# Two attentions: three buffers for turned groups, value products two steps behind, one accumulator bank

## What was changed

The banks for turned groups and the buffers of their parts go from two to three. TensorE multiplies a group one step later, after the turns of the group two steps ahead, so each loop has one more step. The accumulator has one bank instead of two; to free it, VectorE's sum of a finished head comes first in its step, ahead of the scores, and TensorE waits for that sum before the next head's first products. In attention A the second map's first tile lies in a row buffer that is free at that time, which makes room for the third buffer. The diff, attention A (attention B changes in the same way):

```diff
+DEEP = 3
...
-        p_parts = sb("p_parts", [P, 2, 2, 512], F32R)
+        p_parts = sb("p_parts", [P, DEEP, 2, 512], F32R)
...
-        s_ps, t_ps, acc = ps("s", [P, 2, 1024]), ps("t", [P, 2, 512]), ps("acc", [P, 2, 2, OWN])
+        s_ps, t_ps, acc = ps("s", [P, 2, 1024]), ps("t", [P, DEEP, 512]), ps("acc", [P, 2, OWN])
...
-        DELAY, STEPS = JOBS + LAG_A, JOBS * HA + NG_ + LAG_A
+        DELAY, STEPS = JOBS + LAG_A, JOBS * HA + NG_ + LAG_A + 1
...
                 def high(h, g):
                     n = NG_ * h + g
                     act.wait_ge(S["t_done"], n + 1)
-                    if n >= 2:
-                        act.wait_ge(S["pv_done"], n - 1)
-                    a.activation(p_parts[:, n % 2, HI, :], t_ps[:, n % 2, :], ACT.Copy).then_inc(S["p_high"], 1)
+                    if n >= DEEP:
+                        act.wait_ge(S["pv_done"], n - DEEP + 1)
+                    a.activation(p_parts[:, n % DEEP, HI, :], t_ps[:, n % DEEP, :], ACT.Copy).then_inc(S["p_high"], 1)
...
                 for n in range(STEPS):
+                    if DELAY + NG_ < n < DELAY + NG_ * HA and (n - DELAY) % NG_ == 1:
+                        take((n - DELAY) // NG_ - 1)
                     if n < JOBS * HA:
                         scores(*divmod(n, JOBS))
-                    if n >= DELAY:
+                    if DELAY <= n < DELAY + NG_ * HA:
                         low(*divmod(n - DELAY, NG_))
                     if n >= JOBS and n % JOBS == LAG_A - 2 and n // JOBS <= HA:
                         difference(n // JOBS - 1)
-                    if n >= DELAY + NG_ and (n - DELAY) % NG_ == 0:
-                        take((n - DELAY) // NG_ - 1)
                 take(HA - 1)
...
                     if g == 0:
                         pe.wait_ge(v_in[h % 2], 32 * (h // 2 + 1))
-                        if h >= 2:
-                            pe.wait_ge(S["taken"], h - 1)
+                        if h:
+                            pe.wait_ge(S["taken"], h)
...
                 for n in range(STEPS):
                     if n + 1 < JOBS * HA:
                         scores(*divmod(n + 1, JOBS))
-                    if DELAY <= n + 1 < STEPS:
+                    if DELAY <= n + 1 < DELAY + NG_ * HA:
                         turn(*divmod(n + 1 - DELAY, NG_))
-                    if n >= DELAY:
-                        values(*divmod(n - DELAY, NG_))
+                    if n > DELAY:
+                        values(*divmod(n - DELAY - 1, NG_))
```

More of the change, by code:

```diff
@@ L1344, in attention_a @@
         q, dist = queries(k), shaped(k.x_room, (2, PIECE))
-        e0, e1 = sb("e0", [P, 2, WIDE]), sb("e1", [P, WIDE])
+        e0, e1 = sb("e0", [P, 2, WIDE]), [k.row_room, sb("e1", [P, SEQ])]
+        second = lambda qt, k0, wide: e1[qt][:, k0:k0 + wide]
         v_parts = [[sb(f"v_hi{i}", [P, TILES, DVA], F32R), sb(f"v_lo{i}", [P, TILES, DVA], F32R)] for i in range(2)]
-        p_parts = sb("p_parts", [P, 2, 2, 512], F32R)
+        p_parts = sb("p_parts", [P, DEEP, 2, 512], F32R)
         top, sums, recips, mixed = sb("top", [P, 2, 2 * NP_]), sb("sums", [P, 2, 2, NP_]), sb("recips", [P, OT]), sb("mixed", [P, OT])
-        s_ps, t_ps, acc = ps("s", [P, 2, 1024]), ps("t", [P, 2, 512]), ps("acc", [P, 2, 2, OWN])
+        s_ps, t_ps, acc = ps("s", [P, 2, 1024]), ps("t", [P, DEEP, 512]), ps("acc", [P, 2, OWN])
         S = sems(sem, "s_done top_done min_done exp_done recip_done step ready t_done p_high p_low pv_done taken")
@@ L1385, in exponentials @@
                     qt, k0, wide = PIECES[p]
-                    e = (e0[:, h % 2, :], e1[:])[m][:, SPAN[qt] + k0:SPAN[qt] + k0 + wide]
+                    e = second(qt, k0, wide) if m else e0[:, h % 2, SPAN[qt] + k0:SPAN[qt] + k0 + wide]
                     act.wait_ge(S["min_done"], 2 * h + m + 1) if qt else act.wait_ge(S["top_done"], JOBS * h + NP_ * m + 1)
@@ L1409, in _ @@
                         exponentials((n - 1) // JOBS, *order[(n - 1) % JOBS])
-                    if n >= DELAY + NG_ and (n - DELAY) % NG_ == 0:
+                    if n >= DELAY + NG_ and (n - DELAY) % NG_ == 1:
                         next_values((n - DELAY) // NG_ - 1)
@@ L1426, in scores @@
                         dve.wait_ge(S["t_done"], NG_ * (h - 2) + TURNED_BY[qt])
-                    dst = (e0[:, h % 2, :], e1[:])[m][:, SPAN[qt] + k0:SPAN[qt] + k0 + wide]
+                    dst = second(qt, k0, wide) if m else e0[:, h % 2, SPAN[qt] + k0:SPAN[qt] + k0 + wide]
                     v.tensor_tensor_reduce(dst, s_ps[:, n % 2, :], dist[:, DIST_OF[p], :], -SLOPES[h], -NEG, ALU.add, ALU.min,
@@ L1448, in difference @@
                         p = e0[:, h % 2, cols]
-                        v.scalar_tensor_tensor(p, e1[:, cols], mixed[:, qt:qt + 1], p, ALU.mult, ALU.add).then_inc(S["ready"], 1)
+                        v.scalar_tensor_tensor(p, second(qt, k0, wide), mixed[:, qt:qt + 1], p, ALU.mult, ALU.add).then_inc(S["ready"], 1)
                 def low(h, g):
@@ L1453, in low @@
                     dve.wait_ge(S["p_high"], n + 1)
-                    v.tensor_tensor(p_parts[:, n % 2, LO, :], t_ps[:, n % 2, :], p_parts[:, n % 2, HI, :].bitcast(F32), ALU.subtract).then_inc(S["p_low"], 1)
+                    v.tensor_tensor(p_parts[:, n % DEEP, LO, :], t_ps[:, n % DEEP, :], p_parts[:, n % DEEP, HI, :].bitcast(F32), ALU.subtract).then_inc(S["p_low"], 1)
                 def take(h):
                     dve.wait_ge(S["pv_done"], NG_ * (h + 1))
-                    v.reduce_sum(k.oT[:, h, 0:OWN], acc[:, h % 2, :, :].rearrange("p s q -> p q s"), AX.X).then_inc(S["taken"], 1)
+                    v.reduce_sum(k.oT[:, h, 0:OWN], acc[:].rearrange("p s q -> p q s"), AX.X).then_inc(S["taken"], 1)
                 dve.wait_ge(k.dist_in, 16)
                 for n in range(STEPS):
+                    if DELAY + NG_ < n < DELAY + NG_ * HA and (n - DELAY) % NG_ == 1:
+                        take((n - DELAY) // NG_ - 1)
                     if n < JOBS * HA:
                         scores(*divmod(n, JOBS))
-                    if n >= DELAY:
+                    if DELAY <= n < DELAY + NG_ * HA:
                         low(*divmod(n - DELAY, NG_))
@@ L1488, in turn @@
                     pe.wait_ge(S["ready"], NP_ * h + (NP_ - 1 if g < TURNED_BY[0] else NP_))
-                    if n >= 2:
-                        pe.wait_ge(S["p_low"], n - 1)
-                    turn_group(k, pe, t_ps[:, n % 2, :], e0[:, h % 2, :], g).then_inc(S["t_done"], 1)
+                    if n >= DEEP:
+                        pe.wait_ge(S["p_low"], n - DEEP + 1)
+                    turn_group(k, pe, t_ps[:, n % DEEP, :], e0[:, h % 2, :], g).then_inc(S["t_done"], 1)
                 def values(h, g):
@@ L1501, in values @@
                     for kt, cols, rows in group_products(g):
-                        out, both = acc[:, h % 2, :, rows], p_parts[:, n % 2, :, cols]
+                        out, both = acc[:, :, rows], p_parts[:, n % DEEP, :, cols]
                         mm(out, v_hi[:, kt, :], both, start=kt == 0, stop=False, skip_group_check=True)
@@ L1567, in attention_b @@
         JOBS = NP_
-        DELAY, STEPS = NG_ + LAG_B, NG_ * (HB + 1) + LAG_B
+        DELAY, STEPS = NG_ + LAG_B, NG_ * (HB + 1) + LAG_B + 1
         def load_v(eng, h):
@@ L1633, in _ @@
                 for n in range(STEPS):
-                    if n >= DELAY:
+                    if DELAY <= n < DELAY + NG_ * HB:
                         high(*divmod(n - DELAY, NG_))
@@ L1638, in _ @@
                         exponentials(h, EXP_STEPS.index(g))
-                    if n >= DELAY + NG_ and (n - DELAY) % NG_ == 1:
+                    if n >= DELAY + NG_ and (n - DELAY) % NG_ == 2:
                         shifted((n - DELAY) // NG_ - 1)
@@ L1674, in low @@
                     dve.wait_ge(S["p_high"], n + 1)
-                    v.tensor_tensor(p_parts[:, n % 2, LO, :], t_ps[:, n % 2, :], p_parts[:, n % 2, HI, :].bitcast(F32), ALU.subtract).then_inc(S["p_low"], 1)
+                    v.tensor_tensor(p_parts[:, n % DEEP, LO, :], t_ps[:, n % DEEP, :], p_parts[:, n % DEEP, HI, :].bitcast(F32), ALU.subtract).then_inc(S["p_low"], 1)
                 def summed(h):
                     dve.wait_ge(S["pv_done"], NG_ * (h + 1))
-                    v.reduce_sum(o_sum[:, h % 2, :], acc[:, h % 2, :, :].rearrange("p s q -> p q s"), AX.X).then_inc(S["summed"], 1)
+                    v.reduce_sum(o_sum[:, h % 2, :], acc[:].rearrange("p s q -> p q s"), AX.X).then_inc(S["summed"], 1)
                 def place(h):
@@ L1688, in _ @@
                     h, g = divmod(n, NG_)
+                    if DELAY + NG_ < n < DELAY + NG_ * HB and (n - DELAY) % NG_ == 1:
+                        summed((n - DELAY) // NG_ - 1)
                     if h < HB and g in SCORE_STEPS:
@@ L1693, in _ @@
                         v.tensor_scalar(index[:], pages[:], float(PG), page_row[:], ALU.mult, ALU.add).then_inc(S["indexed"], 1)
-                    if n >= DELAY:
```

(23 more changed lines are left out.)

## The computation

```python
def _diff_attn(q, k, v, q_pos, k_pos, slopes, lam):          # attention A: 4 heads, 2 maps, values 128 wide
    s = jnp.einsum('bqmhd,bkmhd->bmhqk', q, k) * (DH_A ** -0.5)
    dist = (q_pos[:, None] - k_pos[None, :]).astype(jnp.float32)
    s = jnp.where(dist >= 0, s - slopes[:, None, None] * dist, NEG_INF)
    p = jax.nn.softmax(s, axis=-1)
    p = p[:, 0] - lam * p[:, 1]
    return jnp.einsum('bhqk,bkhd->bqhd', p, v)

def _forgetting_attn(q, k, v, F_q, F_k, q_pos, k_pos):       # attention B: 8 heads, values 64 wide
    s = jnp.einsum('bqhd,bkhd->bhqk', q, k) * (DH_B ** -0.5)
    s = s + F_q[..., :, None] - F_k[..., None, :]            # (axes swapped to heads first)
    s = jnp.where(q_pos[:, None] >= k_pos[None, :], s, NEG_INF)
    p = jax.nn.softmax(s, axis=-1)
    return jnp.einsum('bhqk,bkhd->bqhd', p, v)
```

## Where the time went without the edit

| | before |
|---|---|
| median of three runs | 957.79 us |
| profiled execution | 961.68 us; span of its slowest core 959.9 us |
| busy share of the span | TensorE 84%, VectorE 58%, ScalarE 36%, GpSimd 20% |
| sums of attention A's accumulators, start | 467.82, 486.97, 504.92, 514.05 us |
| sums of attention B's accumulators, start (three of eight) | 786.61, 798.48, 810.33 us |
| 775 to 840 us (attention B), 65 us: busy | TensorE 57.17, VectorE 46.64, ScalarE 39.88 us; granted clock 1.00 |
| 468 to 500 us (attention A), 32 us: busy | TensorE 25.27, VectorE 25.06, ScalarE 17.92 us; granted clock 0.93 |

### One profiled run, no edit

The page is one execution under the profiler, slowest core; times in us unless marked ns, Lnnn a source line. Parts: engine busy times, 40 slices in busy tenths (PEclk is TensorE's granted clock), DMA queues, the critical chain, the costliest instruction groups (busy, mean ns, idle before and its releaser), DMA issues. The chain is left out here.

```text
span 959.9 us, 11862 instructions; the slowest of 8 cores (938.6 to 959.9 us)
## 1 busy us (share of the span) xinstructions
PE 806.9 (84%) x4541; PEld 656.2 (68%) x4541; DVE 560.8 (58%) x896; ACT 343.6 (36%) x566; POOL 189.4 (20%) x162
## 2 busy tenths in 40 slices
PE   2588788649999999977867999999995688868798
PEld 0155788625877777865656699999984477653498
DVE  0377443035755567648886477666664467764574
ACT  2155444134323233325544322222223266634031
POOL 0122111114422223220003232222221322000200
PEclk9698799968999999997987999999998799978799
DMA  8984498192735655259542033333313555422641
GB/s 260 246 259 98 99 236 179 42 236 73 220 99 173 182 162 159 91 159 232 168 132 86 25 97 96 94 94 94 94 50 122 162 147 155 113 80 111 185 169 46
DMA packets 107629, 132.58 MB, mean 138 GB/s; under 512 B 7032, under 2 KB 82568, under 8 KB 106396
## 3 DMA queue, kind: packets, MB, share of 16 engines
q1 hardware_dynamic: 83764, 113.70, 42.0%
q10 hardware_dynamic: 21248, 10.71, 4.1%
q0 software_dynamic: 2560, 7.41, 2.7%
HBM read 104.23 MB, written 27.57 MB: 137 GB/s over the span
## 5 line engine op out<-in xcount | busy, mean ns | idle before, releaser
L203 PE MATMUL kv_v<-kv_w_hi,key_h_room 128*128 128x512 f32 (+2 forms) x768 | 183.4, 324 | 1.1 <-DVE kv_v_full L1092 1.1
L203 PE MATMUL kv_k<-kv_w_hi,key_h_room 128*128 128x512 f32 x512 | 173.8, 406 | 1.4 <-DVE key_h_room L1069 1.4
L203 PEld LDWEIGHTS kv_v<-kv_w_hi,key_h_room 128*128 128x128 f32 x768 | 129.5, 189 | 12.8 <-issue 1.2
L203 PE MATMUL kv_v<-kv_w_lo,key_h_room 128*128 128x512 f32 (+2 forms) x384 | 123.4, 321 | 0.0
L203 PEld LDWEIGHTS kv_k<-kv_w_hi,key_h_room 128*128 128x128 f32 x512 | 98.7, 193 | 30.5 <-issue 5.5
L366 POOL TENSOR_TENSOR kvk_rstd<-kvk_rstd,keep_neg_half 128x8 f32<-128x8 f32 (+1 forms) x34 | 57.7, 1698 | 250.1 <-DVE kvk_rstd L361 250.1
L203 PE MATMUL kv_k<-kv_w_lo,key_h_room 128*128 128x512 f32 x256 | 103.0, 402 | 0.0
L1069 DVE TENSOR_TENSOR key_h_room<-key_x_room,key_h_room 128x1024 fp32r<-128x1024 f32 x32 | 42.9, 1342 | 64.3 <-ACT key_h_room L983 64.3
L203 PEld LDWEIGHTS kv_v<-kv_w_lo,key_h_room 128*128 128x128 f32 x384 | 72.9, 190 | 5.6
L989 ACT ACTIVATE kv_v_row<-kv_v_full 128x512 fp32r<-128x512 f32 x32 | 20.2, 631 | 156.9 <-DVE kv_v_full L1092 113.4
L203 PE MATMUL own_g<-own_h_hi,own_w_hi 128*128 128x260 f32 x192 | 57.9, 302 | 13.1 <-DVE own_w_lo L552 7.6
(11 more groups left out here) (311 smaller groups left out, 1658.3 us busy)
## 6 DMA issues: line engine op xcount, KB each, us to landing
own_raw<-in_w_in SPq DMA_DIRECT2D x64, 256.0 KB, 9.5
key_x_room<-in_xT_keys SPq DMA_DIRECT2D x32, 512.0 KB, 6.0
scratch_values<-kv_v_row SPq DMA_DIRECT2D x32, 512.0 KB, 3.1
own_raw<-in_w_ada SPq DMA_DIRECT2D x8, 1024.0 KB, 11.5
key_x_room<-in_x_keys SPq DMA_DIRECT2D x16, 512.0 KB, 6.0
attb_v<-scratch_values ACTq DMA_DIRECT2D x6, 1024.0 KB
weights_raw<-in_w_in SPq DMA_DIRECT2D x8, 516.0 KB, 9.8
weights_raw<-in_w_in SPq DMA_DIRECT2D x8, 512.0 KB, 11.3
```

The lines of the kernel that those rows point to most:

```text
L203: ins = k.nc.tensor.matmul(out, left(lp, kt), right(rp, kt), start=first and n == 0, stop=last and n == len(terms) - 1, skip_group_check=True)
```

## Timing with the edit

Run time went down by 1.2%.

The median fell from 957.95 us (one execution more than in the table before) to 946.47 us (944.39 to 948.51). The ratio is 0.9875, 95% interval 0.9844 to 0.9906: 9 to 15 us less. The profiled execution took 946.33 us.

What follows compares the result with a forecast made beforehand. The prediction took TensorE's waits before products to bound attention B, and attention A to be nearer VectorE's limit. Gains of 10.5 + 2 + 3, about 15 us off 957.8, gave 943 us, 80% range 935 to 953.

Steps and rivals of the forecast that it cites:

- What the change removes: Both attention loops: TensorE's waits for low parts before products; in attention B 12.2 us in 23 waits, in A 7.5 us.
- A head of attention B gains 1.5 us: Attention B: later products shorten each head of 11.9 us by about 1.5 us, 10.5 us over seven heads.
- this new wait: Attention B, next head's first turn: it waits for the last exponential, 2.35 us against about 1.8 us of work, 0.6 us.
- 2.2 us of waits gone: Attention B, products without scores ahead: 0.7 us lost three times a head, about 2.2 us, goes away.
- Attention A, 5 us before the extra step: Attention A: 1 us for each of three heads and 2 us in the drain, before the extra steps' cost.
- The ends of the two loops: Drains of attentions A and B: 2 us gained in each, less about 2 us for the extra step of each loop.
- The accumulator bank, a risk of 25 us: Strongest opposing case: VectorE's reduction and TensorE wait on one bank, 2.5 us at each of ten head changes, ending at 968 us.
- The sum: Whole kernel: 10.5 + 2 for attention B and 3 for attention A, about 15 us off 957.8.

## Review

### Why the prediction held, and which term was off

The time, 946.47 us, lies in the range of 935 to 953; 943 was the likeliest case, and a gain of less than 2% the likeliest verdict. The main cause of the outcome is that value products two steps behind the turns, on three buffers, took away TensorE's waits for VectorE's subtraction: 12.2 us in 23 waits became 0.6 us in one in attention B, 7.5 us became 0.5 in attention A. Some of that came back as other waits: for the last exponential in B (2.0 us before, 7.8 after) and for the difference of the two maps in A (8.1 before, 11.7 after). Attention B became 8.0 us shorter and attention A 6.1.

**What the change removes: right, but by both of its parts.** The forecast gave the gain to the later products and had no term for the third buffer. With the products two steps behind on two buffers the kernel took 947.58 us beside 955.37 before, and attention B kept only 1.9 of its 8.0 us: ScalarE's copies then waited 28.5 us for products to free their buffer. With three buffers and the products one step behind it took 960.77 us, and the 12.2 us of waits stood at 13.4. In attention B neither part is worth much without the other. In attention A the later products on two buffers gave 4.5 of 6.1 us, and three buffers alone nothing (86.5 us, 84.9 before). Score products lie in nearly every step there; that this is why A needs the third buffer less was not tested.

The Trainium skill ("Perfetto Trace Analysis", section Optimization Strategy) says that the same gap repeating on the engine that should be saturated can mean too little on-chip room for the next tile. Here it holds only once the order allows it: another bank and buffer alone left the gaps where they were (26 waits), and behind the later products they took a head of attention B from 11.53 to 10.88 us.

**A head of attention B gains 1.5 us: too much; it gained 0.98.** This is the step that failed in size. The forecast saw that the next head's first turn would wait for the last exponential, and sized this new wait at 0.6 us, from the 2.35 us between the turn behind the last score products and the end of that exponential in the trace before. That distance was not to last, as the change itself puts more into ScalarE's part of it. With the sum of a finished head, ScalarE's copy of the half that moves to other partitions comes one step later in attention B:

```diff
-                    if n >= DELAY + NG_ and (n - DELAY) % NG_ == 1:
+                    if n >= DELAY + NG_ and (n - DELAY) % NG_ == 2:
                         shifted((n - DELAY) // NG_ - 1)
```

Before, this copy (0.42 us) ran ahead of the first exponential, and ScalarE still waited for a turn behind it:

```profile
788.24 0.42 ACT L1629 ACTIVATE key_x_room<-key_x_room 64x256 f32<-64x256 f32 x1
789.91 0.60 ACT L1622 ACTIVATE attb_p_parts<-attb_t 128x512 fp32r<-128x512 f32 x1 [1.26 <-PE attb_t L1327]
...
790.41 1.14 ACT L1615 ACTIVATE attb_e<-attb_e,key_x_room 128x1024 f32<-128x1024 f32 x1
```

After the change it stands behind the first exponential (780.59), with no idle time around it:

```profile
778.84 0.60 ACT L1624 ACTIVATE attb_p_parts<-attb_t 128x512 fp32r<-128x512 f32 x1 [1.70 <-PE attb_t L1328]
...
779.33 1.14 ACT L1617 ACTIVATE attb_e<-attb_e,key_x_room 128x1024 f32<-128x1024 f32 x1
...
780.59 0.42 ACT L1631 ACTIVATE key_x_room<-key_x_room 64x256 f32<-64x256 f32 x1
781.03 0.60 ACT L1624 ACTIVATE attb_p_parts<-attb_t 128x512 fp32r<-128x512 f32 x1
781.52 1.14 ACT L1617 ACTIVATE attb_e<-attb_e,key_x_room 128x1024 f32<-128x1024 f32 x1
...
782.65 0.59 ACT L1624 ACTIVATE attb_p_parts<-attb_t 128x512 fp32r<-128x512 f32 x1
783.13 1.15 ACT L1617 ACTIVATE attb_e<-attb_e,key_x_room 128x1024 f32<-128x1024 f32 x1
784.17 0.20 ACT L1617 ACTIVATION_READ_ACCUMULATOR attb_e<-attb_e,key_x_room 128x1 f32 x1
```

From 778.84 to 784.37 ScalarE runs copies and exponentials one after another, 5.5 us with no idle time shown, and its 36% of the span says nothing of it. TensorE's turn at 781.64 is copied only at 782.65, and the last exponential ends 2.73 us after that turn, 0.4 us more than in the trace before. TensorE's next turn starts 1.53 us after the products before it (782.89 to 784.42), where the turn before started after 0.54 (782.00 to 782.54): 1.0 us lost, where 0.6 was forecast. The row and TensorE's work from the next head's first turn to its third close a circle that sets the head. Moving this copy out of the row, behind the head's last copy of a group, brought the 2.73 us to 2.36, as in the trace before, took 0.36 us from each head and brought the kernel to 940.82 us beside 955.37.

The forecast's terms make 1.6 us (2.2 us of waits gone less 0.6 of a new one); beside these 0.4 us, some 0.2 us are missing at one place in a head, where products start 0.59 us after a turn and not 0.35: VectorE's sum and scores stand ahead of the subtraction there. By itself this place does not set a head either. With the sum moved behind the scores of its step it was gone, and so was the sum's own wait of 0.57 us, but the first turn then waited 1.07 us for the exponential where it had waited 0.81, and a head stayed at 10.87 us.

**Attention A, 5 us before the extra step: too little; it lost 6.1.** The forecast took 1 us for each of three heads. On average over the cores 5.4 of these lie ahead of its last score product, where the forecast had 3. On the slowest cores two heads between accumulator sums took 37.1 us before (467.82 to 504.92) and 34.1 us after (466.71 to 500.78), 1.5 us each. TensorE's late scores had held up VectorE, which waits for them 0.7 us in all now, after 3.3; that this is where the further 0.5 us a head comes from was not tested by itself.

**The ends of the two loops, 2 us each less 2 us for the extra steps: about right.** From a loop's last score product to its last sum the mean of the cores fell from 15.8 to 14.6 us in attention B and from 21.4 to 20.7 in attention A, with the extra step in it.

**The accumulator bank, a risk of 25 us: it did not come true.** VectorE waits 0.57 us for TensorE's last products at each head change in attention B, in time that it has to spare. In attention A it waits 0.92 us at one head change and 2.07 us ahead of the last head, where with two banks it had waited not at all and 1.44 us. No run gives the second bank back, so what it costs as a whole is not measured.

**The sum.** The terms came to 15.5 us, called about 15; the stages lost 14.1 us on average over the cores. That these are so near is in part luck, as one term was too large (the heads of B, 10.5 us forecast and 6.9 measured over seven) and one too small (attention A). The median lost 11.5 us, with an interval of 9 to 15 us, so the two do not contradict each other. The metric is the slowest of eight cores, and the stages that the change does not touch vary by more than this difference, as the last section shows.

### What to carry to other kernels

When an engine waits for a chain through two others, moving its consumer one step later can need a buffer more for the step in flight, and the buffer the later consumer: try them together. Here the buffer alone gave nothing, and the later consumer alone most of the gain in one loop and a quarter of it in the other. Then look for the engine whose instructions run without a gap over the stretch in question, whatever its share of the whole span; here moving a 0.42 us copy on a 36% busy engine was worth 0.36 us a head, and removing VectorE's wait of 0.57 us nothing. Take small work whose result can wait out of such a row, and look whether a change that moves a step by one puts such work into it.

### What the runs showed of the hardware

Cores that run the same program differ by 20 us, and little of it lies in the changed loops. Spans of three cores after the change:

```profile
core 1: 925.8 us, clock 0.926
...
core 3: 924.9 us, clock 0.928
...
core 5: 944.5 us, clock 0.916
```

From the first sum of attention B to its last scores all eight took 55.3 to 55.4 us; what came before attention A took 413.2 to 428.6 us, and what came after attention B 101.7 to 108.6 us. Attention A as a whole took 77.3 to 79.8 us and attention B 93.1 to 97.0. A gain of 1% in one stage is read better from that stage.

Issuing a load can hold up the engine that issues it. In attention A ScalarE issues two loads of values one after the other; after the change:

```profile
484.54 2.76 ACTq L1362 DMA_DIRECT2D atta_v_lo<-scratch_values  x1
487.40 0.60 ACT L1398 ACTIVATE atta_p_parts<-atta_t 128x512 fp32r<-128x512 f32 x1 [1.89 <-issue]
```

The second issue took 2.76 us, and the copy behind it began 0.1 us after its end, although ScalarE had then been idle for 1.89 us. The other issue of this kind after the change (2.04 us) and the two before it (2.96 and 3.08 us) were likewise followed by a copy within 0.1 us. That the copy waits for the issue is read from this order; no run here takes the loads away. The change issues them one step later; with three buffers alone they stood there too, and attention A took 86.5 us, so that is not where its gain comes from.
